# Two experts' rows permuted by one-hot products on TensorE instead of stored and gathered again, in a hybrid trunk layer with a mixture of experts

**Profiler page.** The page is one execution under the profiler, slowest core; times in us unless marked ns, Lnnn a source line. Parts: engine busy times, 40 slices in busy tenths (PEclk is TensorE's granted clock), DMA queues, the critical chain, the costliest instruction groups (busy, mean ns, idle before and its releaser), DMA issues.

```text
span 716.2 us, 14435 instructions
## 1 busy us (share of the span) xinstructions
PE 656.6 (92%) x6232; PEld 504.3 (70%) x6232; DVE 365.0 (51%) x639; ACT 195.4 (27%) x382; POOL 115.8 (16%) x148
## 2 busy tenths in 40 slices
PE   6999998799999898889998999998999999999950
PEld 4787776577777556878885556656888787878820
DVE  0408999543728775657666364446212126134344
ACT  0312100447354463323351313412100004013021
POOL 1000000000000205524632000001501031311223
PEclk9999999999999999999999999998899999999985
DMA  9512112011210500200045000238489999999932
GB/s 285 166 41 81 60 59 61 29 59 59 59 31 1 184 1 6 88 4 4 5 165 177 2 9 1 97 136 365 134 308 356 346 399 375 382 397 338 346 130 91
DMA packets 32530, 104.50 MB, mean 146 GB/s; under 512 B 13952, under 2 KB 15616, under 8 KB 28112
## 3 DMA queue, kind: packets, MB, share of 16 engines
q1 hardware_dynamic: 18408, 76.85, 30.7%
q10 hardware_dynamic: 7848, 14.86, 5.6%
q0 software_dynamic: 6208, 11.82, 4.6%
HBM read 97.23 MB, written 16.51 MB: 159 GB/s over the span
## 4 chain that ended last, share of the span: by engine, by line
PE 76%; DVE 17%; issue 2%; ACT 2%; DMA 2%; POOLq 0%; POOL 0%; SPq 0%; DVEq 0%
PE ps L1766 16%; PE ps L2395 16%; PE ps L2132 8%; PE ps L2404 8%; DVE r_unit L1085 7%; PE ps L1989 2%; PE ps L1973 2%; DVE r_unit L1101 2%; PE ps L2376 2%; PE ps L1761 1%; PE ps L2168 1%; PE ps L1673 1%; PE ps L2110 1%; PE ps L2012 1%; PE ps L2143 1%
## 5 line engine op out<-in xcount | busy, mean ns | idle before, releaser
L1766 PE MATMUL ps<-r_x 128*128 128x288 f32 x768 | 188.7, 407 | 0.0
L1766 PEld LDWEIGHTS ps<-r_x 128*128 128x128 f32 x768 | 145.7, 190 | 41.4 <-issue 1.5
L2395 PE MATMUL ps<-mix,r_unit 128*128 128x128 f32 x1024 | 117.2, 275 | 0.9 <-DVE mix L1612 0.9
L2395 PEld LDWEIGHTS ps<-mix,r_unit 128*128 128x128 f32 x1024 | 115.8, 192 | 1.7 <-issue 1.7
L2404 PE MATMUL ps<-r_unit,mix 128*128 128x512 f32 x128 | 57.7, 593 | 1.4 <-issue 1.4
L1085 DVE SCALAR_TENSOR_TENSOR r_unit<-r_unit,par 128x606 f32<-128x606 f32 x60 | 51.0, 850 | 2.1
L1623 DVE TENSOR_TENSOR mix<-r_gdn,ps 128x256 f32<-128x256 f32 x16 | 6.7, 421 | 77.4 <-ACT r_gdn L1000 69.1
L787 ACT COPY r_proj<-ps 128x288 f32<-128x288 f32 x25 | 10.0, 399 | 124.5 <-PE ps L1766 124.4
L2404 PEld LDWEIGHTS ps<-r_unit,mix 128*128 128x128 f32 x128 | 23.1, 190 | 25.2 <-issue 25.2
L529 POOL MEMSET r_unit<- 128x2048 f32 x1 | 1.8, 1810 | 235.3 <-DVE r_unit L1188 235.3
L1291 DVE STREAM_TRANSPOSE r_unit<-r_unit 128x256 f32<-128x256 f32 (+1 forms) x40 | 17.3, 441 | 37.5 <-ACT r_unit L860 37.3
(11 more groups left out here) (409 smaller groups left out, 1028.0 us busy)
## 6 DMA issues: line engine op xcount, KB each, us to landing
r_unit<-in_w_gu SPq DMA_DIRECT2D x16, 2048.0 KB, 9.4
r_unit<-in_w_dn SPq DMA_DIRECT2D x16, 1024.0 KB, 10.3
r_x<-in_w_in SPq DMA_DIRECT2D x24, 512.0 KB, 3.7
slots_y<-mix ACTq DMA_DIRECT2D x16, 512.0 KB, 9.0
r_x<-in_xT SPq DMA_DIRECT2D x4, 576.0 KB, 7.6
r_proj<-in_x_tok SPq DMA_DIRECT2D x4, 512.0 KB, 9.0
x_rows<-r_proj ACTq DMA_DIRECT2D x4, 512.0 KB, 3.1
r_unit<-in_w_out SPq DMA_DIRECT2D x3, 512.0 KB, 6.2
```

Of the source, the lines that this page charges most:

```text
L1766: last = mm(ps[:, 2 * (j % 2) + h, 0:HALF], wring[j % RING][:, k], xT[:, k, h * HALF:(h + 1) * HALF], start=(k == 0), stop=(k == KD - 1))
L2395: last = mm(ps[:, 2 + x, col], wgu[x][:, k, col], xbT[x][:, k], start=(k == 0), stop=(k == KD - 1))
```

**Starting point.**

- median of 3 runs: 722.55 us (722.26 to 724.79)
- profiled execution: its time / span in the trace: 717.96 us / 716.2 us
- TensorE / VectorE / ScalarE / GpSimd busy: 92% / 51% / 27% / 16% of the span
- the experts' first product (line 2395), one matmul: 275 ns, x1024
- the experts' second product (line 2404), one matmul record: 593 ns, x128 (each matmul leaves two records)
- VectorE pass over 128x1024 from PSUM (line 1628): 1.28 us
- experts' part of the span: about 504 us to the end

**Reference program.**

```python
def hier_moe(x, wg, bg, we, be, w_gate, w_up, w_down):
    ...
    gp, gi = lax.top_k(pg, 1)
    ...
    ep, ei = lax.top_k(jax.nn.softmax(le, axis=-1), TOP_K_IN_GROUP)
    wts = gp * ep / jnp.sum(ep, -1, keepdims=True)
    eid = gi * EXPERTS_PER_GROUP + ei
    combine = jnp.sum(jax.nn.one_hot(eid, N_EXPERTS, dtype=F32) * wts[..., None], axis=1)
    y = jnp.zeros((T, D), F32)
    for e in range(N_EXPERTS):
        h = jax.nn.silu(xt @ w_gate[e]) * (xt @ w_up[e])
        y = y + combine[:, e:e + 1] * (h @ w_down[e]).astype(F32)
    return y.reshape(B_, L, D).astype(x.dtype)
...
    x = layer_norm(DN_ALPHA * x + m, lp['ln2_g'], lp['ln2_b'])
```

**Patch.** The rows of experts 14 and 15 are not stored and gathered any more. Each of their slots looks up the place of its token in the last group (a small DRAM list of tokens, read by an indirect DMA), VectorE turns these places into one-hot matrices of 128 x 128, and TensorE multiplies them with the rows in SBUF, summing both experts for each block of 128 tokens in banks 2 to 5. VectorE adds that to the gathered rows of experts 12 and 13, in a memory that GpSimd has zeroed. The second product of expert 15 goes to banks 0 and 1. The statistics and norms of group 2 stand before and around the last SiLU and the last hidden product. Empty slots of the last two experts read the last token's row instead of none.

```diff
--- before.py
+++ after.py
@@ -82,12 +82,12 @@
 
 STAGES = {
     "pe": """g_decp g_tokp g_pairs c_mean c_var g_sumq g_sumk w_w w_a w_gatep w_ksum w_bonp
-             o_log r_rank r_tab r_grank""",
+             o_log r_rank r_tab r_grank x_perm0 x_perm1""",
     "act": """rows_log c_gate g_dec g_texp g_eg c_sq c_rstd c_sig g_sig g_sq g_zsig g_rsq w_lora g_rs
              w_sg w_asig w_gate w_e w_e5 w_sq w_krs""",
     "vec": """rows_neg rows_done g_tok c_glu g_prep c_taps g_taps c_cen c_lin c_done g_silu
              w_small g_norm w_mix w_cum w_cprev w_k1 w_bon w_prep o_lg o_w2
-             r_mask r_slots""",
+             r_mask r_slots x_pos""",
 }
 AFTER = {n: i + 1 for v in STAGES.values() for i, n in enumerate(v.split())}
 
@@ -236,7 +236,8 @@
 
 
         x1_rows = nc.dram_tensor("x1_rows", (T, D), F32, kind="Internal").ap()
-        slots_y = [nc.dram_tensor(f"slots_y{g}", (n * CAP, D), F32, kind="Internal").ap() for g, n in enumerate((4, 4, 4, 3, 1))]
+        slots_y = [nc.dram_tensor(f"slots_y{g}", (n * CAP, D), F32, kind="Internal").ap() for g, n in enumerate((4, 4, 4, 2))]
+        token_list = nc.dram_tensor("token_list", (T, 4), mybir.dt.int32, kind="Internal").ap()
         group_list = nc.dram_tensor("group_list", (GROUPS * GCAP, 4), mybir.dt.int32, kind="Internal").ap()
         xb = [carve(rU, 12288 + i * D, D)[0] for i in range(2)]
         (xbT0, xbT1, yb0, yb1, hT0, hT1, _) = carve_all(rM, 0, [KD, P], [KD, P], [D], [D], [2, P], [2, P])
@@ -247,8 +248,8 @@
         xb += [yacc[:, 4], hT.rearrange("p f t -> p (f t)")[:, 0:D], carve(rG, 4 * D, D)[0], hg.rearrange("p f t -> p (f t)")[:, 0:D]]
         RX = len(xb)
         squares = carve(rG, 3 * D, D)[0]
-        (slot_w, hitg, group_hit, in_group, group_at, later,  f_mean, f_rstd, _) = carve_all(
-            rX, slots_end, [EXPERTS], [NT, GROUPS], [NT, GROUPS], [NT, GROUPS], [NT], [NT], [2 * GROUPS], [2 * GROUPS])
+        (slot_w, hitg, group_hit, in_group, group_at,  f_mean, f_rstd, slot_pos, to_pos, _) = carve_all(
+            rX, slots_end, [EXPERTS], [NT, GROUPS], [NT, GROUPS], [NT, GROUPS], [NT], [2 * GROUPS], [2 * GROUPS], [2, 2], [2, 2, P])
         (slot_c, rank, pos, M1, M2, Mx, sl, _) = carve_all(
             rX, slots_at, [3 * P + EXPERTS + NT + GROUPS], [NT, EXPERTS], [NT, EXPERTS], [NT, EXPERTS], [NT, EXPERTS],
             [NT, EXPERTS], [2, NT])
@@ -260,7 +261,9 @@
         idx = ctx.enter_context(nc.sbuf_tensor("slot_index", [P, 2 * NT + 1], mybir.dt.int32))
         of_token = ctx.enter_context(nc.sbuf_tensor("of_token", [P, 4 * NT], mybir.dt.int32))
         of_token = of_token[:, :].rearrange("p (i c) -> p i c", c=4)
-        group_pos = ctx.enter_context(nc.sbuf_tensor("group_pos", [P, NT], mybir.dt.int32))
+        last_tokens = ctx.enter_context(nc.sbuf_tensor("last_tokens", [P, 2], mybir.dt.int32))
+        of_slot = ctx.enter_context(nc.sbuf_tensor("of_slot", [P, 8], mybir.dt.int32))
+        of_slot = of_slot[:, :].rearrange("p (j c) -> p j c", c=4)
         of_pos = ctx.enter_context(nc.sbuf_tensor("of_pos", [P, 8 * GROUPS], mybir.dt.int32))
         of_pos = of_pos[:, :].rearrange("p (b c) -> p b c", c=4)
         block_tokens = ctx.enter_context(nc.sbuf_tensor("block_tokens", [P, EXPERTS], mybir.dt.int32))
@@ -478,6 +481,9 @@
                     down(e, x, ld_f)
 
             weights(1, 1, 1)
+            sp.wait_ge(S["vec_stage"], AFTER["r_slots"])
+            sp.dma_start(token_list[0:TP].rearrange("(i p) c -> p i c", p=P), of_token[:, 0:NT - 1]).then_inc(S["st_list"], 16)
+            sp.dma_start(token_list[TP:], of_token[LOW, NT - 1]).then_inc(S["st_list"], 16)
             sp.wait_ge(S["st_pos"], 16 * NT)
             sp.dma_start(of_pos, group_list.rearrange("(b p) c -> p b c", p=P)).then_inc(S["ld_pos"], 16)
             with sp.Fori(1, EXPERTS // 2 - 1) as pair:
@@ -518,6 +524,7 @@
             nc.gpsimd.memset(rU[:, 0:2 * T], 0.0)
             nc.gpsimd.memset(states[:, 0], 0.0).then_inc(S["j_zero"], 1)
             nc.gpsimd.memset(of_token, 0)
+            nc.gpsimd.memset(of_slot, EMPTY)
             nc.gpsimd.memset(of_pos, EMPTY).then_inc(S["fill"], 1)
             nc.gpsimd.memset(Fp, 0.0)
             nc.gpsimd.memset(Fs, 0.0)
@@ -606,24 +613,20 @@
 
                 if e >= RX:
                     pool.wait_ge(S["x_yv"], e - RX + 1)
-                pool.indirect_dma_start(xb[e % RX], None, x1_rows[:, :], bass.IndirectOffsetOnAxis(block_tokens[:, e:e + 1], 0),
+                j = e - (EXPERTS - 2)
+                tokens = block_tokens[:, e:e + 1] if j < 0 else last_tokens[:, j:j + 1]
+                pool.indirect_dma_start(xb[e % RX], None, x1_rows[:, :], bass.IndirectOffsetOnAxis(tokens, 0),
                                         bounds_check=T - 1, oob_is_err=False).then_inc(ld_xb[e % RX], 16)
 
             def group_rows(g, b, k):
 
                 last = g == GROUPS - 1
-                if k < 2:
-                    pool.wait_ge(st_yb[0], 16 * (2 * g + 2))
-                    pool.wait_ge(st_yb[1], 16 * (2 * g + (1 if last else 2)))
-                    if 0 < g < GROUPS - 1:
-                        pool.wait_ge(st_o[b], 16 * g)
-                else:
-                    pool.wait_ge(st_yb[1], 16 * (2 * g + 2))
-                    pool.wait_ge(ld_got[2 * b + 1], 16 * (g + 1))
-                rows = (3 * CAP if k < 2 else CAP) if last else 4 * CAP
-                pool.indirect_dma_start(got[g][:, b, min(k, 1)], None, slots_y[g + k // 2][:, :],
-                                        bass.IndirectOffsetOnAxis(of_pos[:, 2 * g + b, (0, 1, 3)[k]:(1, 2, 4)[k]], 0),
-                                        bounds_check=rows - 1, oob_is_err=False).then_inc(ld_got[2 * b + min(k, 1)], 16)
+                for x in range(2):
+                    pool.wait_ge(st_yb[x], 16 * (2 * g + (1 if last else 2)))
+                if 0 < g < GROUPS - 1:
+                    pool.wait_ge(st_o[b], 16 * g)
+                pool.indirect_dma_start(got[g][:, b, k], None, slots_y[g][:, :], bass.IndirectOffsetOnAxis(of_pos[:, 2 * g + b, k:k + 1], 0),
+                                        bounds_check=(2 if last else 4) * CAP - 1, oob_is_err=False).then_inc(ld_got[2 * b + k], 16)
 
             def group_out(g, b):
 
@@ -636,7 +639,7 @@
             pool.wait_ge(S["vec_stage"], AFTER["r_slots"])
             pool.wait_ge(S["st_fill"], 16)
             for i, (t0, n) in enumerate(TILES):
-                pool.indirect_dma_start(group_list[:, :], bass.IndirectOffsetOnAxis(group_pos[0:n, i:i + 1], 0), of_token[0:n, i], None,
+                pool.indirect_dma_start(group_list[:, :], bass.IndirectOffsetOnAxis(of_token[0:n, i, 3:4], 0), of_token[0:n, i], None,
                                         bounds_check=GROUPS * GCAP - 1, oob_is_err=False).then_inc(S["st_pos"], 16)
             for e in range(3, 10):
                 block_rows(e)
@@ -654,10 +657,18 @@
                 elif g == 1:
                     for e in range(14, EXPERTS):
                         block_rows(e)
+                    pool.wait_ge(S["st_list"], 32)
+                    for j in range(2):
+                        e = EXPERTS - 2 + j
+                        pool.indirect_dma_start(of_slot[:, j], None, token_list[:, :], bass.IndirectOffsetOnAxis(block_tokens[:, e:e + 1], 0),
+                                                bounds_check=T - 1, oob_is_err=False).then_inc(S["ld_slot"], 16)
                     for b in range(2):
                         group_out(g, b)
-            for k in (1, 0, 2):
-                for b in range(2):
+            pool.wait_ge(S["x_gu"], EXPERTS - 1)
+            o(G.memset(got[GROUPS - 1], 0.0))
+            pool.wait_ge(S["y_sum"], 2 * GROUPS - 2)
+            for b in range(2):
+                for k in range(2):
                     group_rows(GROUPS - 1, b, k)
             for g in range(GROUPS - 2, GROUPS):
                 for b in range(2):
@@ -908,8 +919,6 @@
 
             def y_rows(e):
 
-                if e == EXPERTS - 1:
-                    return slots_y[GROUPS][:, :]
                 return slots_y[e // 4][e % 4 * CAP:(e % 4 + 1) * CAP]
 
             exps(0)
@@ -998,7 +1007,7 @@
                     if mid or known >= 2:
                         act.wait_ge(S["x_h"], e - 1)
                     A(hs, ps[:, 2 + (x + 1) % 2, 0:FF], ACT.Silu).then_inc(S["x_silu"], 1)
-                if mid or known >= 2:
+                if 2 <= e < EXPERTS:
                     act.wait_ge(S["x_yv"], e - 1)
                     act.dma_start(y_rows(e - 2), yb[x]).then_inc(st_yb[x], 16)
 
@@ -1012,8 +1021,11 @@
                 A(rstd, rstd, ACT.Sqrt, bias=LN_EPS * TWO_A ** 2, scale=1.0 / D).then_inc(S["y_stat"], 1)
 
             for e in range(EXPERTS + 2):
+                if e == EXPERTS:
+                    for b in range(2):
+                        group_stat(GROUPS - 2, b)
                 expert(e // 2, e % 2, e)
-                if e % 4 == 0 and e > 4:
+                if e in (8, 12):
```

(57 more changed lines are left out.)

**Effect.** Change in run time: -1.2%.

| | before | after |
|---|---|---|
| median | 722.4 us (717.41 to 724.79) | 712.54 us (711.06 to 714.61) |
| profiled execution: time / span | 717.96 / 716.2 us | 711.7 / 709.9 us |
| last expert's first product starts | 675.54 us | 676.09 us |
| from there to the end of the span (the tail) | 40.7 us | 33.8 us |

The ratio of the times is 0.9883 (0.9849 to 0.9916): 8.5 us less, somewhere between 6.1 and 10.9. With four runs on each side the difference of the two medians, 9.9 us, is a rougher figure for the same thing. All but 0.1 us of the tail's 6.9 us can be followed in the two traces. The start of the last expert differs by 0.55 us the other way.

A forecast was written before the change was run, and what follows sets the result against it. The tail's chain bounds the time: last second product, VectorE's pass, store and gather of the last expert's rows, then norms. The first last norm comes 6.1 us sooner, so 722.55 minus 6.1 gives 716.4 us, range 713.8 to 719.6.

The forecast's parts named there:

- the trip to DRAM: In the tail, store (4.16 us) and gather (3.87 us) of the last expert's rows stand on the chain; the change removes them.
- two stretches of TensorE work: Eight permuting products after the last product, two times 3.7 us: first block complete at 693.5, second at 697.2.
- the first of the last norms: First norm of the last group starts after VectorE's sum ends at 698.5, 6.1 us sooner than 704.60.
- the length of the products: On TensorE, the last product takes 3.7 us and the permuting ones two times 3.7 us, if the clock stays full.
- The gathers of experts 12 and 13: The last group's earlier gather should land before 691, because its rows are stored by about 683.
- The norms moved forward: Moving the third group's norms ahead on VectorE lets it take the last sums at once; no separate size given.
- The feared delay of the last hidden product: The norm put before the last hidden product delays it by 2 us; part of the case ending near 724 us.
- The banks: The last second product no longer waits 1.43 us for its banks, starting at 686.1 instead of 687.55.
- The strongest way to the other side: TensorE's clock falls during permutation (about 6 us) and the hidden product is delayed 2 us: near 724 us; no separate chance.
- The table loads: Two more activation table loads, 1.28 us each: one before SiLU with about a microsecond spare, one behind VectorE's second sum.

**Why the prediction was right.**

**Main cause.** The kernel got faster because the rows of the last two experts no longer go to DRAM and back before the last norms. The gain lies in the tail, the time from the start of the last expert's first product to the end: 40.7 us before, 33.8 us with the change. Before, 13.4 us lay between the end of the last second product and the start of the first last norm, with a store of 4.16 us, an issue and a gather of 3.87 us in it; with the change it is 8.3 us, of which 6.9 are the matrix products that reorder the rows. A further 1.7 us come from the last expert's second product, which no longer waits 1.43 us for its banks, runs 0.25 us shorter, and ended 14.0 instead of 15.7 us after the last expert's start. That is 5.1 + 1.7 = 6.8 of the tail's 6.9 us. With everything of the change but the permutation, the tail was 41.2 us against 40.7 before and the time ratio 1.0003: the rest brings nothing as long as the trip stays. The permutation in turn brought only 1.5 us by itself; the moved norms and the free banks are what lets it reach 6.9.

**What the prediction held.** It said that the end is set by the trip to DRAM, that two stretches of TensorE work replace it, and that the first of the last norms would start 6.1 us sooner. It started 6.8 us sooner, measured from the last expert's start (22.3 instead of 29.1 us behind it). The term that was off is the length of the products: taken as 3.7 us each from the product that had stood behind a wait, where a product in an unbroken row takes 3.44 (three of them: 10.3 instead of 11.1 us). The gathers of experts 12 and 13 were to land before 691 us; the four landed between 688.7 and 693.0, each before VectorE needed it (the first block's at 691.34, the second's at 694.91), so the later landing cost nothing.

The forecast time was 716.4 us with a range of 713.8 to 719.6. The median of the four timed runs was 712.5, below that range; the ratio of 0.9883 applied to the 722.55 us that the forecast started from gives 714.1, inside it. The ratio's interval (6.1 to 10.9 us less) holds both the forecast 6.1, at its edge, and the 6.9 of the tail. What the timed runs show beyond 6.9 us is not explained by the traces, so the mechanism is borne out better than the size of the total. The part before the last expert moved by up to 5.9 us between the profiled executions of all the kernels, with a granted clock of 0.95 to 1.00 in the first 100 us, and no difference of the kernels was found there; whether that is all of it stays open.

**The norms moved forward.** The prediction gave the moved norms of the third group (group 2 in the code) as what lets VectorE take the last sums at once. That holds: with the permutation and the other banks but these norms back behind the last result, the tail was 37.6 us, 3.7 us longer, with 5.6 us of norms standing between the last result and the first sum. The feared delay of the last hidden product (the input of the last expert's second product) did not come: it was ready 1.3 us before TensorE wanted it, in spite of one more table load.

**The banks.** Counted as 1.43 us in the prediction, they are worth 4.8 us once the norms are moved: with everything else of the change but the last product back in its old banks the tail was 38.6 us. VectorE's pass that frees those banks now stands behind a norm, so in that run TensorE idled 2.85 us, and then made the product in 5.37 instead of 3.44 us, most of it at half clock (granted clock 0.50 and 0.65 in the two windows from 692 to 696 us). The prediction did not see that moving the norms makes the bank change necessary. Neither part is worth much alone: the permutation without both brings 1.5 us, with the banks added 3.1, with the norms added 2.1, with both 6.9.

**The strongest way to the other side** was the clock falling during the permutation. It did not: TensorE had no gap, and the granted clock stayed at 1.00 (2.4 GHz) until the products ended. In the run with the old banks it did fall, during the product ahead of the permutation, which shows that the danger was real; the 6 us that the prediction put on it were not tested.

**The table loads.** The prediction counted two more, 1.28 us each, one before SiLU and one hidden behind the second sum. Both were there and off the chain. The Trainium skill, page "ScalarE: Activation LUTs", section "What ACT_TABLE_LOAD costs", gives about 1.28 us for the load and about 1.38 us for a drain, 2.66 us together for every switch to a different set. The trace agrees with the first number (1.28) and shows nothing of the second: in the changed kernel SiLU and the square root each start 0.01 to 0.02 us after their load ends. By an estimate from that page's figure, the drain before SiLU alone would have used up the 1.3 us to spare.

**The trip.** The Trainium skill, page "DMA: Bandwidth & Descriptors", section "Anatomy of one DMA — SWDGE (gpsimd) path", gives a GpSimd-issued transfer about 2.0 us plus its bytes over 436 GB/s, most of the fixed part being the confirmation of the write. For the at most 128 rows of 4 KB of one gather that is an estimate of 3.2 us. The critical gather of the kernel before took 3.87 us, and 3.35 us in the run with everything but the permutation: near the estimate, and above it. The store of the same size, from ScalarE's queue, took 4.16 us before, with four gathers issued just ahead of it or during it, and 2.58 us in that other run, where one gather was issued during it. The trip's price is thus that of this traffic; that the traffic made the difference was not tested.

**What bounds the end now.** Doubling the permuting products lengthened the tail by their full 6.9 us; leaving them out shortened it by only 1.35. A faster permutation alone is thus worth about 1.35 us at most, in these single traces. Behind it stand VectorE's four passes for the sums, and ScalarE's statistics with a table load of 1.28 us.

**What to carry to other kernels.**

When the end of a kernel waits for rows that make a trip through DRAM only to be reordered, ask whether an engine that is then idle can reorder them on chip: 6.9 us of matrix products replaced a store, an issue and a gather in a stretch of 13.4 us. Look then at what else stands in each engine's program between the last result and its use; here the reordering of the rows was worth 1.5 us alone and 6.9 us once the norms and the banks were out of its way. Test such parts one by one against the whole change, not only against the kernel before: each looked small there.

**What was not expected of the hardware.**

A gap on TensorE cost more than its own length. Behind a wait of 1.43 us, in the kernel before and in the one with the permutation alone, the next product of 8 records took 3.69 us at full clock; behind a wait of 2.85 us, in one trace, the same product took 5.37 us, with a granted clock of 0.50 and 0.65 in the two windows that hold most of it. The clock was still full while the engine idled, and fell about a microsecond after it had begun to work again.

A gain made ahead of GpSimd's queue can vanish in it: in the run with everything but the permutation the last product ended 1.7 us sooner and its rows were stored by 692.32 us, but their gather was issued only at 696.23 us, after four others of 1.3 us each.
